# Both activations of an even head before both roots: one ScalarE table switch for key and query together

## The diff under test

In the four even heads ScalarE makes the query's SiLU and square right behind the key's square, the decay's clamps, one evacuation and a weight split. Then it loads the table for logarithm and exponential once, and makes the key's root, the two exponentials (`dt` now ahead of `dm`) and the query's root. TensorE sums the query's square after five steps of unit 1, ahead of the key's product `kk`, which now stands after seven steps.

```diff
-E_PE = ("rows", "l2k", "kk", "l2q", "tk", "kq", ...
+E_PE = ("rows", "l2k", "l2q", "kk", "tk", "kq", ...
-E_ACT = (..., "k_sq", "dt_lo", "dm_lo", "k_ln", "k_inv", "dm", "dt", "qs", "q_sq", "q_ln", "q_inv",
+E_ACT = (..., "k_sq", "dt_lo", "dm_lo", "qs", "q_sq", "k_ln", "k_inv", "dt", "dm", "q_ln", "q_inv",
@@ even_scalar
             e_act.done(nc.scalar.activation(sq[:, :], ks[:, :], ACT.Square), "k_sq")
-            load_table(LN_EXP)
             e_pool.wait(act, h, "df")
             e_act.done(nc.scalar.activation(dt_[:, :], dm[:, :], ACT.Relu, scale=-1.0), "dt_lo")
             e_act.wait(act, h, "dt_lo")
             e_act.done(nc.scalar.activation(dm[:, :], dm[:, :], ACT.Relu), "dm_lo")
             evacuate_conv(act, phase, i, 0, cbuf)
-            e_pe.wait(act, h, "l2k")
-            inverse_root("k", 0, 1.0)
-            e_act.wait(act, h, "dm_lo")
-            e_act.done(nc.scalar.activation(dm[:, :], dm[:, :], ACT.Exp, scale=-1.0), "dm")
             ahead(split_hi, act, phase, i, 2)
-            e_act.done(nc.scalar.activation(dt_[:, :], dt_[:, :], ACT.Exp, scale=-1.0), "dt")
-            load_table(SILU)
             e_dve.wait(act, h, "cq")
             e_act.done(nc.scalar.activation(qs[:, :], cs[:, :], ACT.Silu), "qs")
+            e_pe.wait(act, h, "l2k")
             e_act.wait(act, h, "qs")
             e_act.done(nc.scalar.activation(sq[:, :], qs[:, :], ACT.Square), "q_sq")
             load_table(LN_EXP)
+            inverse_root("k", 0, 1.0)
+            e_act.wait(act, h, "dm_lo")
+            e_act.done(nc.scalar.activation(dt_[:, :], dt_[:, :], ACT.Exp, scale=-1.0), "dt")
+            e_act.done(nc.scalar.activation(dm[:, :], dm[:, :], ACT.Exp, scale=-1.0), "dm")
             e_pe.wait(act, h, "l2q")
             e_dve.wait(act, h, "kT")
             inverse_root("q", 2, 1.0)
@@ even_tensor
             squares(0, "l2k")
-            U(1, 0, 6)
+            U(1, 0, 5)
+            e_act.wait(pe, h, "q_sq")
+            squares(2, "l2q")
+            U(1, 5, 7)
 
             e_dve.wait(pe, h, "kT")
             by_chunk(0, lambda c: at(kT, c), lambda c: at(kT, c))
             e_pe.done(mm(mx[0:TS, 1, 0:TS], kT[:, TP:T], kT[:, TP:T]), "kk")
-            e_act.wait(pe, h, "q_sq")
-            squares(2, "l2q")
-            U(1, 6, 8)
+            U(1, 7, 8)
             e_dve.wait(pe, h, "A")
```

More of the change, by code:

```diff
@@ L292 @@
 A_DVE = ("zero", "gate", "sum", "ad", "relu", "softplus", "neg", "g", "gc0", "gc")
-E_PE = ("rows", "l2k", "kk", "l2q", "tk", "kq", "P1", "P2", "Q2", "P4", "Q4", "P8", "Q8", "tv", "P16", "Q16",
+E_PE = ("rows", "l2k", "l2q", "kk", "tk", "kq", "P1", "P2", "Q2", "P4", "Q4", "P8", "Q8", "tv", "P16", "Q16",
         "P32", "Q32", "P64", "Q64",
@@ L296 @@
         "os", "onorm", "Ss")
-E_ACT = ("gr", "eg", "ks", "k_sq", "dt_lo", "dm_lo", "k_ln", "k_inv", "dm", "dt", "qs", "q_sq", "q_ln", "q_inv",
+E_ACT = ("gr", "eg", "ks", "k_sq", "dt_lo", "dm_lo", "qs", "q_sq", "k_ln", "k_inv", "dt", "dm", "q_ln", "q_inv",
          "p2", "p4", "p8", "vs", "p16", "p32", "p64", "yah", "uu0", "uu1", "uu2", "us_", "uu3", "o_sq", "o_ln", "o_inv", "ybh")
```

## What the kernel has to compute

```python
qkv, conv_qkv_new = causal_dwconv(jnp.concatenate([q, k, v], axis=-1), conv_qkv_prev, conv_qkv_w)
qkv = jax.nn.silu(qkv.astype(F32))
q, k, v = jnp.split(qkv, 3, axis=-1)
q = l2norm(split_heads(q, DN_HEADS)) * (DN_HEAD_DIM ** -0.5)
k = l2norm(split_heads(k, DN_HEADS))
...
def l2norm(x):
    return x * lax.rsqrt(jnp.sum(x * x, axis=-1, keepdims=True) + EPS)
...
    decay = jnp.exp(jnp.where(causal, G[..., :, None] - G[..., None, :], -jnp.inf))
    a_mat = jnp.eye(c, dtype=F32) + jnp.einsum('bnhid,bnhjd->bnhij', kb, kc) * decay * strict
    u_base = lax.linalg.triangular_solve(a_mat, vb, left_side=True, lower=True, unit_diagonal=True)
    ...
    aqk = jnp.einsum('bnhid,bnhjd->bnhij', qc, kc) * decay
```

## The kernel as it stood

| what | value |
|---|---|
| median of 3 runs | 1831.08 us (1828.91 to 1836.43) |
| profiled execution | 1829.4 us, span 1827.6 us |
| TensorE busy | 1744.5 us, 95% |
| VectorE busy | 1029.5 us, 56% |
| ScalarE busy | 765.6 us, 42% |
| GpSimd busy | 1001.7 us, 55% |
| head from 158.5 to 257.0 us | TensorE busy 93.62 of 98.50 us, granted clock 0.98 |
| of it, 190.0 to 200.0 us | TensorE busy 10.00 of 10.00 us, granted clock 1.00 |

### One profiled run, no edit

How to read it: one execution, slowest core, us unless ns; L and a number is a source line. 1 busy time by engine, 2 the same in 40 slices (tenths; PEclk the granted TensorE clock), 3 DMA queues, 4 the chain that set the end, 5 groups by cost and what they waited for, 6 DMA issues and landing times.

```text
span 1827.6 us, 33263 instructions
## 1 busy us (share of the span) xinstructions
PE 1744.5 (95%) x12827; PEld 1683.5 (92%) x12827; DVE 1029.5 (56%) x1395; ACT 765.6 (42%) x1218; POOL 1001.7 (55%) x1135
## 2 busy tenths in 40 slices
PE   8999999988899999999999999999997999999997
PEld 6898998987899999999999999999996999999996
DVE  3545555555783684576354455356357765674764
ACT  4626253344553353354343233323327552552451
POOL 3544435353986686675343343344346975785662
PEclk8999999998999999999999999999998999999998
DMA  5113121311234234223342342244142232232221
GB/s 156 48 36 82 46 70 46 82 49 46 59 87 120 59 93 116 62 86 97 87 123 71 97 133 88 80 122 122 52 128 77 81 114 72 82 99 86 82 81 52
DMA packets 254342, 154.03 MB, mean 84 GB/s; under 512 B 5136, under 2 KB 246549, under 8 KB 254240
## 3 DMA queue, kind: packets, MB, share of 16 engines
q1 hardware_dynamic: 239888, 140.25, 26.9%
q10 hardware_dynamic: 14352, 12.39, 2.1%
HBM read 138.26 MB, written 14.36 MB: 84 GB/s over the span
## 4 chain that ended last, share of the span: by engine, by line
PE 34%; issue 17%; POOL 14%; DVE 9%; DMA 3%; ACT 2%; POOLq 0%; DVEq 0%; ACTq 0%; SPq 0%
PE acc L561 20%; POOL ring_lo L553 9%; PE acc L904 8%; PE mx L904 4%; DVE w_sum L1189 3%; POOL ring_lo L797 3%; DMA raw<-in_ffn_w_up 2%; PE mx L2192 1%; DMA raw<-in_ffn_w_gate 1%; DVE raw L1189 1%; POOL t_lo L1124 1%; DVE ring_lo L792 1%; PE mx L1555 1%; DVE f_g L1246 0%; DVE h_raw L1264 0%
## 5 line engine op out<-in xcount | busy, mean ns | idle before, releaser
L553 POOL TENSOR_TENSOR ring_lo<-raw,ring_hi 128x256 fp32r<-128x256 f32 x404 | 314.0, 809 | 511.7 <-ACT ring_hi L545 511.7
L797 POOL TENSOR_TENSOR ring_lo<-raw,ring_hi 128x256 fp32r<-128x256 f32 (+1 forms) x432 | 396.1, 942 | 121.8 <-ACT ring_hi L784 120.4
L561 PE MATMUL acc<-xn_hi,ring_hi 128*128 128x288 f32 x1328 | 308.1, 314 | 15.2 <-POOL ring_lo L553 7.5
L561 PE MATMUL acc<-xn_hi,ring_lo 128*128 128x288 f32 x1328 | 286.0, 297 | 0.0
L561 PE MATMUL acc<-xn_lo,ring_hi 128*128 128x288 f32 x1328 | 285.5, 297 | 0.0
L784 ACT ACTIVATE ring_hi<-raw 128x512 fp32r<-128x512 f32 (+1 forms) x272 | 164.3, 613 | 207.6 <-PE acc L561 127.2
L561 PEld LDWEIGHTS acc<-xn_hi,ring_hi 128*128 128x128 f32 x1328 | 214.9, 191 | 31.1 <-issue 17.7
L561 PEld LDWEIGHTS acc<-xn_lo,ring_hi 128*128 128x128 f32 x1328 | 215.3, 190 | 0.0
L561 PEld LDWEIGHTS acc<-xn_hi,ring_lo 128*128 128x128 f32 x1328 | 215.2, 190 | 0.0
L797 POOL TENSOR_TENSOR ring_lo<-w_sum,ring_hi 128x256 fp32r<-128x256 f32 x160 | 149.2, 954 | 67.5 <-ACT ring_hi L784 67.5
L545 ACT ACTIVATE ring_hi<-raw 128x1024 fp32r<-128x1024 f32 x101 | 106.3, 1056 | 163.9 <-PE acc L561 163.3
(11 more groups left out here) (382 smaller groups left out, 3907.8 us busy)
## 6 DMA issues: line engine op xcount, KB each, us to landing
raw<-in_odd_w_in SPq DMA_DIRECT2D x48, 512.0 KB, 3.9
raw<-in_ffn_w_gate SPq DMA_DIRECT2D x44, 512.0 KB, 3.8
raw<-in_ffn_w_up SPq DMA_DIRECT2D x44, 512.0 KB, 3.8
raw<-in_ffn_w_down SPq DMA_DIRECT2D x32, 512.0 KB, 3.9
raw<-in_even_w_in SPq DMA_DIRECT2D x29, 512.0 KB, 4.1
r_s<-in_state_ret SPq DMA_DIRECT2D x8, 1024.0 KB, 5.7
raw<-in_odd_w_out SPq DMA_DIRECT2D x16, 512.0 KB, 3.8
out<-r_s ACTq DMA_DIRECT2D x8, 1024.0 KB, 4.5
```

The costliest lines, as they stand in the source:

```text
L553: ins = nc.gpsimd.tensor_tensor(w_lo[:, d, piece], raw[:, s, piece], w_hi[:, d, piece].bitcast(F32), ALU.subtract)
L561: ins = nc.tensor.matmul(out, w, mv[:, tokens], start=first and n == 0, stop=last and n == 2)
L797: ins = nc.gpsimd.tensor_tensor(ring_lo[:, r, piece], src[:, piece], ring_hi[:, r, piece].bitcast(F32), ALU.subtract)
```

## Measured

New time over old: 1.0156, so slower.

The changed kernel takes 1859.11 us in the median, against 1832.34 us for the kernel before in the same comparison. The ratio is 1.0156, with a 95% interval of 1.013 to 1.0182. It is slower by about 27 us.

The account below looks back on a forecast made before the run. The prediction took a chain through ScalarE and VectorE, not matmul work, to bound the four even heads. Starting the query's scaling 1.35 us earlier per head gave 5.4 us for four heads, hence 1825.5 us, range 1818 to 1832.

Parts of the forecast that it names:

- two table loads fewer per head: On ScalarE in each even head: two table loads of 1.28 us each go, but their 10 us are not won whole.
- the sum: In an even head: step times from the query's activation near 171.0 to its scaling, able to start about 178.4, 179.77 before.
- TensorE's wait for the query's square: On TensorE in every even head: the 1.85 us wait, 7.8 us in all, would be lost.
- a wait of about 0.75 us for the key: On TensorE in the even heads: a new wait of about 1 us, as the key's root comes four microseconds later.
- The earlier start of 1.35 us per head: On VectorE in the four even heads: the query's scaling can start 1.35 us earlier, 5.4 us for four heads.
- the forecast gain: Over the four even heads: 1.35 us earlier per head, 5.4 us in all, which should reach the end.
- The way to the other side that was named: Serial inverse levels: clock drops there, 5 us at 0.66 lose 1.7 us per head; chain gains half, about 1835 us.

## Looking back

### Why the prediction was wrong

**The forecast.** It said that, with two table loads fewer per head on ScalarE, VectorE could start scaling the query 1.35 us earlier in each of the four heads, and that this would reach the end: 1825.5 us. It gave a slowdown of over 0.5% a chance of 0.06. The kernel took 1859.11 us against 1832.34.

**The main cause.** In three of the four heads VectorE's scaling of the query took 7.69 us, against 1.3 to 1.9 us in the kernel before. It reads two tensors from SBUF, and GpSimd, started 0.05 us ahead of it, ran two masks, a weight split and a product back to back, 7.1 us in all, before it let VectorE in. In the second head TensorE waited 7.05 us for it and then worked at a granted clock of 0.50 (1.2 GHz). With GpSimd held until the scaling was done, and nothing else changed, the scaling took 0.76 us in all heads and the kernel 1831.22 us, a ratio to the kernel before of 0.998. With every wait and order of the change kept but the root written to PSUM, so that the scaling read one tensor from SBUF, it took 0.75 us beside the running GpSimd and the kernel 1829.06 us.

The Trainium skill's page "SBUF — State Buffer", section "Who interferes with whom", says that a VectorE instruction with two inputs in SBUF contends with a GpSimd instruction that reads SBUF, and that one with at most one such input, outside VectorE's two-port modes, does not. The changed kernel and the one with the root in PSUM agree: 7.69 us with two inputs, 0.75 with one. The section "SBUF: two separate sides" of this page of the Trainium skill says that whichever of the two starts first holds the shared ports for the whole instruction. Here the measurement goes further: GpSimd held VectorE off over several instructions, 7.1 us.

**The step that failed.** The prediction carried the scaling over at its old duration and asked only when it could start. In the second head of the kernel before, the scaling started during GpSimd's second mask, and behind that mask GpSimd stood idle for 2.1 us, because ScalarE had not yet made the next weight's high part. That idle time was what let the scaling through:

```profile
181.59 1.05 ACT L545 ACTIVATE ring_hi<-raw 128x1024 fp32r<-128x1024 f32 x1
182.72 2.77 POOL L553 TENSOR_TENSOR ring_lo<-raw,ring_hi 128x256 fp32r<-128x256 f32 x4 [2.12 <-ACT ring_hi L545]
```

In the new order that high part was done 1.6 us behind VectorE's last pass on the decay matrix, where it had come 7.1 us behind it, so GpSimd's pause vanished, and both engines were released by the same step. No term of the sum stood for what GpSimd would do in the new order. In the kernel before, filling the same pause by moving two GpSimd products ahead of the weight split took the scaling to 2.9 to 3.2 us and the kernel to 1839.65 us, against 1834.60.

**How the time adds up in one head.** From the key's activation to the second inverse level, the second head takes 31.3 us instead of 22.0. Of the 9.3 us, 6.2 are the longer scaling, 0.3 its later start, 1.1 the product behind it at the lower clock (2.48 instead of 1.42 us), and 1.8 the time between the first and the second level, there too at the lower clock (0.1 us is won back elsewhere). When VectorE scales the output of the last head, the changed kernel is 29.4 us late, and the span is 29.6 us longer: the whole loss arises in these heads.

**Why the last head escaped.** There the scaling started 0.05 us before GpSimd, took 0.76 us, and GpSimd's first small mask waited instead (0.89 instead of 0.31 us). What turned the order of the two starts there is not shown.

**What was right, and a second miss.** TensorE's wait for the query's square shrank from 7.8 to 1.3 us, and a wait of about 0.75 us for the key came, as forecast (about 1 us). The earlier start of 1.35 us per head did not come whole in the change as made: in the second and third head the scaling started later than before behind the key's activation (14.46 us instead of 14.14 in the second), in the first and last 0.95 and 0.47 us earlier. The sum had two other passes of VectorE on this path at their old lengths, and they too were stretched beside GpSimd. The query's last tap took 1.5 to 2.0 us instead of 1.0, with the weight split of unit 2 now beside it, and the decay's scaling 1.57 instead of 0.69, beside GpSimd's mask. With GpSimd held back until these passes and two later ones were done, the scaling started 12.1 to 12.7 us behind the key's activation, 1.1 to 2.2 us earlier than in the same head before, and the kernel took 1823.45 us against 1829.03, ratio 0.9952 (0.9937 to 0.9968). So the forecast gain could be had, but only with these waits, and their own share in it is not shown.

**The way to the other side that was named** was a clock drop moved into the inverse levels, about 1835 us. The drop did come there, at 0.50. But it also came with GpSimd held only for the query's scaling: in the second head the first inverse level then took 4.5 us, as in the changed kernel, against 2.7 before, and that kernel took no longer than the one before. The drop can have cost part of the forecast gain; it was not the cause of the 27 us.

### What to carry to other kernels

When a change moves one engine's work forward, look at what GpSimd will be doing beside every VectorE pass that reads two tensors from SBUF: if GpSimd starts first, that pass can last as long as GpSimd's unbroken run (7.69 us here) and not its own 0.76. A pass that looks cheap in the trace may owe this to a pause of GpSimd which nothing in the program guarantees. Two cures brought the time back to that of the kernel before: to make GpSimd wait for the pass, and to keep one operand of the pass in PSUM. A pause put into GpSimd's run helped most of the way (1837.57 us).

### What the runs showed of the hardware that was not expected

- GpSimd's instructions, issued one behind the other without having to wait, kept VectorE out over four groups of work, 7.1 us. The scaling got in only where GpSimd had to wait: for another engine, as in the kernel before (2.1 us), or just for its own last result, a gap of about 0.08 us in the trace. In three kernels the blocked pass ended 0.62 us behind the instruction ahead of that gap. One such wait put in after the first mask cut the pass from 7.69 to 2.11 us and the kernel from 1859 to 1838 us.
- In the changed kernel the same instruction took 7.69 us where it started 0.05 us behind GpSimd, and 0.76 us where it started 0.05 us ahead of it.
- One input in PSUM was enough for a VectorE pass to keep its length beside GpSimd: 0.75 us for the query's scaling with its root in PSUM. The changed kernel shows it without that edit: in the last head a 64x64 pass of the first inverse level with one input in PSUM took 0.21 us beside GpSimd's weight split, and the next one of the same size, with both inputs in SBUF, 2.55 us.
